# Order of the expert items, of the leading modulation units and of the router's products

## The edit

The items come in the order 4, 2, 3, 3, 3, 2, 3, 2 strips (before: 4, 2, 3, 3, 2, 3, 2, 3), so the loop holds two strips in place of three, with one more overflow level; the loop's hidden transposes still turn three strips. The leading units come in the order 0, 2, 1, 3, and the first norm is modulated in two halves; the products of TensorE ahead of the first mixer are reordered. The router computes ranks first, selects the first item's tokens from them, and then the counts; an exponential is run once ahead of it. The table that ranked the overflow is computed, so that the router's constants are 56 columns and OVER more instead of 304 and OVER more. The diff, without name and layout changes:

```diff
@@ -45,22 +45,23 @@
 
 
 STRIP = 32
-ITEM_STRIPS = (4, 2, 3, 3, 2, 3, 2, 3)
-ITEM_RANK = (0, 7, 1, 2, 6, 3, 5, 4)
+ITEM_STRIPS = (4, 2, 3, 3, 3, 2, 3, 2)
+ITEM_RANK = (0, 7, 1, 2, 3, 6, 4, 5)
 FIXED = NEXP - 1
-OVER_STRIPS = 3
+OVER_STRIPS = 2
 OVER_CAP = STRIP * OVER_STRIPS
-LEVELS = 2
+LEVELS = 3
+TURNED_STRIPS = 3
 OVER = 512 // (STRIP * min(ITEM_STRIPS) + 1)
 ITEMS = NEXP + OVER
 VIRT = NEXP * (1 + LEVELS)
-THREES = sum(1 for _n in ITEM_STRIPS[:FIXED] if _n == OVER_STRIPS)
+THREES = sum(1 for _n in ITEM_STRIPS[:FIXED] if _n == 3)
 OTHERS = FIXED - THREES
 
 
 def threes_before(i):
 
-    return sum(1 for n in ITEM_STRIPS[:i] if n == OVER_STRIPS)
+    return sum(1 for n in ITEM_STRIPS[:i] if n == 3)
 
 
 def strips_of(i):
@@ -152,7 +154,8 @@
 
 
 
-ADA_FIRST = 4
+ADA_LEAD = (0, 2, 1, 3)
+ADA_FIRST = len(ADA_LEAD)
 ADA_MIX = {6: 4, 22: 5, 24: 6, 26: 7, 28: 8, 30: 9}
 ADA_FF = {0: [(0, 10), (0, 11)]}
 for _n, (_k, _c) in enumerate([("gate", 1), ("gate", 2), ("down", 0), ("gate", 3), ("down", 1), ("gate", 4),
@@ -166,7 +169,7 @@
 def ada_before(phase, l, n):
 
     if phase == "mix" and l == 0:
-        return [(0, c) for c in range(ADA_FIRST)] if n == 0 else [(0, ADA_MIX[n])] if n in ADA_MIX else []
+        return [(0, c) for c in ADA_LEAD] if n == 0 else [(0, ADA_MIX[n])] if n in ADA_MIX else []
     if phase == "mix":
         return ADA_MIX1 if n == 0 else []
     return ADA_FF.get(n, [])
@@ -847,14 +850,14 @@
 
             keep_ada(0)
             keep_x()
-            keep_ada(1)
             act.wait_ge(x_kept, 4)
             for p in range(4):
                 square(p)
-            keep_ada(2)
+            keep_ada(1)
             keep_vectors(0)
             keep_vectors(1)
             norm_root(0)
+            keep_ada(2)
             keep_ada(3)
             for H in range(HALVES):
                 n = norm_before(H)
@@ -877,6 +880,7 @@
                         act.wait_ge(stored, 64)
             task(HALVES - 1)
             norm_root(3)
+            act.activation(small[:, 190:191], minus_half[:, :], ACT.Exp)
             act.wait_ge(stored, 64 * DEPTH)
             for n, b in enumerate(RES_BANKS):
                 t, half = res_part(n)
@@ -997,13 +1002,13 @@
                 dve.wait_ge(stat_done, n + 1)
                 ts(rstd, ps[:, 0, 0:256], 1.0 / D, EPS, ALU.mult, ALU.add).then_inc(ms_done, 1)
 
-            def norm_scale(n):
+            def norm_scale(n, k, count):
 
                 l, s = divmod(n, 2)
-                dve.wait_ge(mod_kept, (ADA_FIRST, 10, 16, 24)[n])
-                link(stt(scaleT[:, s, :, :], modT[:, l, 24 * s + 8:24 * s + 16, :], 1.0,
-                         vecT[:, l, V_N2 if s else V_N1:(V_N2 if s else V_N1) + 8].unsqueeze(2)
-                         .to_broadcast([P, 8, 2]), ALU.add, ALU.mult))
+                dve.wait_ge(mod_kept, (k // 2 + 2, 10, 16, 24)[n])
+                at = (V_N2 if s else V_N1) + k
+                link(stt(scaleT[:, s, k:k + count, :], modT[:, l, 24 * s + 8 + k:24 * s + 8 + k + count, :], 1.0,
+                         vecT[:, l, at:at + count].unsqueeze(2).to_broadcast([P, count, 2]), ALU.add, ALU.mult))
 
             def norm_unit(k):
 
@@ -1054,16 +1059,16 @@
                 for k in range(0, KT, 2):
                     ins = norm_unit(k)
                 link(ins)
-                for a in range(ADA_FIRST):
-                    keep_modulation(a)
-                norm_scale(0)
-                norm_modulate(0, 0)
-                for c_ in range(2):
-                    lo(0, c_)
-                for k in range(0, KT, 2):
-                    if k + 2 < KT:
-                        norm_modulate(0, k + 2)
-                    norm_lo(0, k)
+                for half in range(2):
+                    for a in (2 * half, 2 * half + 1):
+                        keep_modulation(a)
+                    norm_scale(0, 4 * half, 4)
+                    for k in (4 * half, 4 * half + 2):
+                        norm_modulate(0, k)
+                    for k in (4 * half, 4 * half + 2):
+                        if half == 0:
+                            lo(0, k // 2)
+                        norm_lo(0, k)
 
             def wide_col(a, n):
 
@@ -1426,38 +1431,44 @@
             link(tt(tq[:, 4:6], tq[:, 2:4], tq[:, 0:2], ALU.subtract))
             tt(mask, oh1, oh2, ALU.add).then_inc(mask_done, 1)
 
+            iota = consts[:, K_IOTA:K_IOTA + P]
+
+            def slots_of(dst, src, q, S, done):
+
+                rows = STRIP * S
+                for t in range(2):
+                    ins = ts(dst[:, t, 0:rows], iota[:, 0:rows], src[:, 0, t:t + 1], src[:, q, t:t + 1], ALU.is_equal,
+                             ALU.mult)
+                ins.then_inc(done, 1)
+
+            lead = vals[:, :, :, 0]
             dve.wait_ge(pair_exp, 1)
             link(ts(tq[:, 6:8], tq[:, 4:6], 1.0, None, ALU.add))
+            dve.wait_ge(pos_done, 1)
+            link(dve.tensor_copy(vals[:, 0, :, :], ps[:, 1, 0:16].rearrange("p (g e) -> p g e", g=2)))
+            slots_of(sel, lead, 1, strips_of(0), sel_done)
+
             link(dve.reciprocal(tq[:, 6:8], tq[:, 6:8]))
             link(tt(tq[:, 4:6], tq[:, 4:6], tq[:, 6:8], ALU.mult))
             tt(oh1, oh1, col(tq[:, 6:8]).to_broadcast([P, 2, 8]), ALU.mult)
             link(tt(oh2, oh2, col(tq[:, 4:6]).to_broadcast([P, 2, 8]), ALU.mult))
-            tt(vals[:, 2, :, :], oh1, oh2, ALU.add)
-
-            dve.wait_ge(pos_done, 1)
-            dve.tensor_copy(vals[:, 0, :, :], ps[:, 1, 0:16].rearrange("p (g e) -> p g e", g=2))
-            link(dve.tensor_copy(counts, ps[:, 1, 16:24]))
-
-            iota = consts[:, K_IOTA:K_IOTA + P]
+            link(tt(vals[:, 2, :, :], oh1, oh2, ALU.add))
+            slots_of(selg, lead, 2, strips_of(0), selg_done)
+            dve.wait_ge(counted, 1)
+            link(dve.tensor_copy(counts, ps[:, 3, 16:24]))
 
             def staged_select(n, src, S):
 
                 dve.tensor_copy(stage, src).then_inc(staged, 1)
-                dve.wait_ge(staged, n + 1)
-                rows = STRIP * S
-                for t in range(2):
-                    ts(sel[:, t, 0:rows], iota[:, 0:rows], stage[:, 0, t:t + 1], stage[:, 1, t:t + 1], ALU.is_equal,
-                       ALU.mult)
-                    ins = ts(selg[:, t, 0:rows], iota[:, 0:rows], stage[:, 0, t:t + 1], stage[:, 2, t:t + 1],
-                             ALU.is_equal, ALU.mult)
-                ins.then_inc(sel_done, 1)
+                dve.wait_ge(staged, n)
+                slots_of(sel, stage, 1, S, sel_done)
+                slots_of(selg, stage, 2, S, selg_done)
 
             def select(n, S):
 
                 staged_select(n, tab[:, :, :, n:n + 1].rearrange("p q t i -> p q (t i)") if isinstance(n, int) else
                               tab[:, :, :, bass.ds(n, 1)].rearrange("p q t i -> p q (t i)"), S)
 
-            staged_select(0, vals[:, :, :, 0], strips_of(0))
 
 
             def row(a):
@@ -1894,15 +1910,15 @@
             pe.wait_ge(cond_ready, 1)
             ada(0)
             turn_x()
+            turn_ada(0)
             ada(1)
-            turn_ada(0)
-            ada(2)
+            pe.wait_ge(setup, 2)
+            stat(0)
             turn_ada(1)
             pe.wait_ge(x_kept, 4)
             turn_vectors(0)
             turn_vectors(1)
-            pe.wait_ge(setup, 2)
-            stat(0)
+            ada(2)
             turn_ada(2)
             ada(3)
             turn_ada(3)
@@ -1952,15 +1968,14 @@
                         ins.then_inc(h2_turned, 1)
             pe.wait_ge(mask_done, 1)
             upper = consts[:, K_UP:K_UP + P]
-            mm(ps[:, 1, 0:8], upper, mask[:, 0, :], start=True, stop=True)
-            mm(ps[:, 1, 8:16], ones[:, :], mask[:, 0, :], start=True, stop=False)
-            mm(ps[:, 1, 8:16], upper, mask[:, 1, :], start=False, stop=True)
-            mm(ps[:, 1, 16:24], ones[:, :], mask[:, 0, :], start=True, stop=False)
-            mm(ps[:, 1, 16:24], ones[:, :], mask[:, 1, :], start=False, stop=True).then_inc(pos_done, 1)
+            mm(ps[:, 1, 0:16], upper, mask.rearrange("p t e -> p (t e)"), start=True, stop=False)
+            mm(ps[:, 1, 8:16], ones[:, :], mask[:, 0, :], start=False, stop=True).then_inc(pos_done, 1)
+            mm(ps[:, 3, 16:24], ones[:, :], mask[:, 0, :], start=True, stop=False)
+            mm(ps[:, 3, 16:24], ones[:, :], mask[:, 1, :], start=False, stop=True).then_inc(counted, 1)
 
 
             pe.wait_ge(h2_kept, 4)
-            def gather(n, S):
+            def gather(n, S, turned):
 
                 rows = STRIP * S
                 pe.wait_ge(sel_done, n)
@@ -1969,8 +1984,9 @@
                         ins = mm(ps[:, B_SIDE + k // 4, rows * (k % 4):rows * (k % 4) + rows],
                                  h2tok[:, t, P * k:P * k + P], sel[:, t, 0:rows], start=(t == 0), stop=(t == 1))
                 ins.then_inc(xe_t, 1)
+                pe.wait_ge(selg_done, n)
                 for t in range(2):
```

(53 more changed lines are left out.)

## The program it belongs to

```python
def moe_swiglu(h, w_router, w_g, w_u, w_d):
    shp = h.shape
    t = h.reshape(-1, D_MODEL)
    logits = (t @ w_router).astype(jnp.float32)
    top_v, top_i = lax.top_k(logits, TOP_K)
    top_w = jax.nn.softmax(top_v, axis=-1)
    gate = jnp.sum(jax.nn.one_hot(top_i, N_EXPERTS, dtype=jnp.float32) * top_w[..., None], axis=1).astype(h.dtype)
    out = jnp.zeros_like(t)
    for e in range(N_EXPERTS):
        out = out + gate[:, e:e + 1] * swiglu(t, w_g[e], w_u[e], w_d[e])
    return out.reshape(shp)

def trunk_layer(x, cvec, l, P, ctx):
    mod = (jax.nn.silu(cvec) @ P['w_ada'][l] + P['b_ada'][l]).reshape(cvec.shape[0], 1, 6, D_MODEL)
    shift1, scale1, gate1, shift2, scale2, gate2 = (mod[:, :, i] for i in range(6))
    h = rmsnorm(x, P['g_norm1'][l]) * (1 + scale1) + shift1
...
    x = x + gate1 * (jnp.sum(gates * proj, axis=2) @ P['w_o'][l])
    h2 = rmsnorm(x, P['g_norm2'][l]) * (1 + scale2) + shift2
    # even layer: f = swiglu(h2, ...), odd layer: f = moe_swiglu(h2, ...)
    x = x + gate2 * f
```

## Where the time went without the edit

| what | value |
|---|---|
| time, median of 3 runs | 1799.06 us (1798.27 to 1802.53) |
| profiled execution: time, span | 1798.53 us, 1796.7 us |
| TensorE matmuls busy | 1709.7 us (95%) |
| VectorE, ScalarE busy | 649.9 us (36%), 520.2 us (29%) |
| read from memory | 521.93 MB, 291 GB/s over the span |
| issued loads of up, gate and down weights of experts | 56 each: eight items of seven chunks |
| chain that ended last | PE 80%, DMA 9%, DVE 6%, ACT 2% |

### Profiler output for the unedited kernel

How to read it: one execution, slowest core, us unless ns; L and a number is a source line. 1 busy time by engine, 2 the same in 40 slices (tenths; PEclk the granted TensorE clock), 3 DMA queues, 4 the chain that set the end, 5 groups by cost and what they waited for, 6 DMA issues and landing times.

```text
span 1796.7 us, 31768 instructions
## 1 busy us (share of the span) xinstructions
PE 1709.7 (95%) x14239; PEld 1049.7 (58%) x14239; DVE 649.9 (36%) x1037; ACT 520.2 (29%) x828; POOL 90.8 (5%) x105
## 2 busy tenths in 40 slices
PE   4999998999999899999899999999999899988998
PEld 2899987989999789998433333333333333323333
DVE  3387676444444567776300021202112011120112
ACT  3445534433334445443100111112111121211211
POOL 3020041000000010031000000000000000000000
PEclk9999998999999999999899999999999999999999
DMA  9364587667765544456678899999999999999992
GB/s 352 124 241 148 189 295 246 226 247 281 275 235 182 190 147 147 141 179 226 256 288 301 313 394 400 401 398 396 399 399 401 399 398 397 395 399 398 396 397 109
DMA packets 208631, 525.71 MB, mean 293 GB/s; under 512 B 5204, under 2 KB 11554, under 8 KB 201328
## 3 DMA queue, kind: packets, MB, share of 16 engines
q1 hardware_dynamic: 206240, 519.68, 77.7%
q0 software_dynamic: 2256, 4.01, 0.9%
HBM read 521.93 MB, written 1.74 MB: 291 GB/s over the span
## 4 chain that ended last, share of the span: by engine, by line
PE 80%; DMA 9%; DVE 6%; ACT 2%; issue 1%; POOL 1%; SPq 1%; ACTq 0%; DVEq 0%; POOLq 0%
PE ps L2016 12%; PE ps L1573 11%; PE ps L1575 10%; PE ps L1574 10%; PE ps L2062 10%; DMA e_raw<-in_w_e_gate_dram 6%; PE ps L2003 5%; PE ps L2022 5%; PE ps L2010 4%; PE ps L1579 3%; DVE wlo L976 1%; PE ps L1637 1%; PE ps L2078 1%; DMA raw<-in_w_e_gate_dram 1%; PE ps L1969 1%; PE ps L2057 1%
## 5 line engine op out<-in xcount | busy, mean ns | idle before, releaser
L1573 PE MATMUL ps<-acts_hi,whi 128*128 128x256 f32 x1600 | 463.8, 290 | 21.1 <-DVE acts_lo L1025 7.0
L1574 PE MATMUL ps<-acts_lo,whi 128*128 128x256 f32 x1600 | 455.0, 284 | 0.0
L1575 PE MATMUL ps<-acts_hi,wlo 128*128 128x256 f32 x1600 | 454.9, 284 | 0.0
L1573 PEld LDWEIGHTS ps<-acts_hi,whi 128*128 128x128 f32 x1600 | 308.9, 193 | 41.0 <-issue 27.4
L976 DVE TENSOR_TENSOR wlo<-raw,whi 128x1024 fp32r<-128x1024 f32 (+1 forms) x220 | 264.9, 1245 | 177.3 <-ACT whi L647 177.2
L1574 PEld LDWEIGHTS ps<-acts_lo,whi 128*128 128x128 f32 x1600 | 309.3, 193 | 0.8 <-issue 0.7
L1575 PEld LDWEIGHTS ps<-acts_hi,wlo 128*128 128x128 f32 x1600 | 309.1, 193 | 0.0
L647 ACT ACTIVATE whi<-raw 128x1024 fp32r<-128x1024 f32 (+1 forms) x220 | 219.8, 1049 | 63.2 <-PE ps L1575 26.3
L2010 PE MATMUL ps<-e_raw,KTt 128*32 128x512 f32 x504 | 219.8, 592 | 2.8 <-DMA e_raw<-in_w_e_gate_dram 2.8
L2016 PE MATMUL ps<-e_raw,KTt 128*32 128x512 f32 x1464 | 214.3, 592 | 0.0
L1540 DVE TENSOR_TENSOR big<-ps,big 96x512 f32<-96x512 f32 x28 | 19.2, 687 | 381.8 <-ACT big L906 381.8
(11 more groups left out here) (309 smaller groups left out, 2020.4 us busy)
## 6 DMA issues: line engine op xcount, KB each, us to landing
e_raw<-in_w_e_up_dram SPq DMA_DIRECT2D x39, 2048.0 KB, 19.3
e_raw<-in_w_e_gate_dram SPq DMA_DIRECT2D x38, 2048.0 KB, 23.7
e_raw<-in_w_e_down_dram SPq DMA_DIRECT2D x37, 2048.0 KB, 19.3
raw<-in_w_ada_dram SPq DMA_DIRECT2D x24, 2048.0 KB, 8.1
raw<-in_w_in_dram SPq DMA_DIRECT2D x22, 2048.0 KB, 8.9
raw<-in_w_e_down_dram SPq DMA_DIRECT2D x19, 2048.0 KB, 19.1
raw<-in_w_e_gate_dram SPq DMA_DIRECT2D x18, 2048.0 KB, 23.4
raw<-in_w_e_up_dram SPq DMA_DIRECT2D x17, 2048.0 KB, 19.1
```

The lines of the kernel that those rows point to most:

```text
L1573: mm(out, a_hi, b_hi, start=start, stop=False, skip_group_check=shared)
L1574: mm(out, a_hi, b_lo, start=False, stop=False, skip_group_check=shared)
L1575: return mm(out, a_lo, b_hi, start=False, stop=stop, skip_group_check=shared)
```

## Expected

The prediction took the norm on the vector engine to bound the start and DMA the experts; 4 (start) + 2.8 (router) + 10 (item order) = 16.8 us off 1799 gave 1782 us, range 1773 to 1791.

## Timing with the edit

New time over old: 0.9912, so faster.

The kernel after took 1783.74 us (median of 4, 1783.04 to 1784.59); the kernel before took 1798.68 us beside it. The ratio is 0.9912 (95% interval 0.9899 to 0.9926): 14.9 us less. The profiled execution has a span of 1781.2 us, where that of before had 1796.7 us.

The account below looks back on a forecast made before the run.

Parts of the forecast that it names:

- 4 us at the start: Start: first dense matmul some 4 us earlier, as half the norm needs only two leading units; first mixer weights prevent more.
- 2.8 in the router: Ahead of the first gather: about 2.3 us from matmuls, copy, staging and selects that leave, 0.5 us from smaller constants load.
- 10 in the order of the items: Experts, bound by DMA: with two strips last, 14 us less, minus some 3 us for held-up loads; taken as 10 us.
- 10 us of work left after the loads: End of experts: with two strips last, the tensor engine waits for loads to the end, then has about 10 us left.
- 14 us saved: End of experts: 14 us less with two strips last; before, loads end at about 1762 us and tensor work at 1786.6.
- some 3 us lost again: Experts: some 3 us lost if three three-strip items in a row fill the nine slots and hold up the loads.
- all of this would carry on: Dense part: the start's some 4 us carries on, because the dense part keeps the tensor engine busy.
- The strongest way to slower: Experts: the run of three items stalls loads by 25 us, time becomes about 1807 us; chance of slower 0.03.

## Afterwards

### Why the prediction was right, and which of its terms were off

The forecast was 1782 us, 16.8 us off, from three terms: 4 us at the start, 2.8 in the router, 10 in the order of the items. The time was 1783.74 us, 14.9 off (15.5 by the spans of the profiled executions).

**The main cause: the strips of the last item.** The expert part is bound by its loads: from 1060 to 1750 us they run at 394 to 404 GB/s in the kernels before and after, whether TensorE is fully busy or idle for a tenth of a stretch. From the copy of the first gathered tokens to the end of the loads the kernel before took 895.0 us, the kernel after 895.8, and the one with the old order alone put back 894.2. So the order hardly moves the end of the loads; what it sets is how long TensorE works on afterwards. With three strips last it worked on for 23.5 us after the loads had ended (1761.9 to 1785.4), with two strips last for 14.0 us (1757.4 to 1771.4). With the old order alone put back the kernel took 1793.07 us; with a run of three three-strip items but three strips last 1793.71 us; with two strips last and no such run 1782.8 us. Of what differs between these orders, the strips of the last item sort the times. The last of these kernels shows the limit of the account: its loads were held up by about 5 us ahead of the last item and took 899.0 us, and 2.8 us less of work behind them made up for part of that.

TensorE reads 96% busy in the profile of after and 95% before, and yet it is not what bounds this part. Nor do its waits tell the time: kernels with 12.4 and 16.1 us of waits for weights took 1783.74 and 1782.8 us, kernels with 21.1 and 23.7 us took 1793.07 and 1793.71. The Trainium skill warns of the first number ("Perfetto Trace Analysis", Identifying the Most-Contended Engine): the busy share of matmuls is no good measure of how close TensorE is to its roofline. No run here measures that distance; what the traces show is that the share moved by one point while the span fell by 15.5 us.

**The size of that term.** The sum took 10 us of work left after the loads, 14 us saved, and some 3 us lost again as three three-strip items in a row fill the slots. Measured were 14.0 us left, 9.5 us saved, and about 0.8 us lost. The loss is read so: TensorE led by 5.3 us when the experts began, and the loads ended only 4.5 us earlier. A part that the prediction didn't have, 1.5 us, came from the finish: with two strips the last result needs two copies, with three strips four copies and an addition, and from the first copy to the end of the span it took 9.7 us where it had been 11.3. Together 9.5 + 1.5 - 0.8 = 10.2 us, near 10 because the errors cancel, which is luck. The saving was over-sized at both ends. Before, TensorE worked on until 1785.4 us and not 1786.6, the time of a later copy. After, 14.0 us were left and not 10. Of these 4 us the clock explains about 1.7: from the last gate and up products to its end TensorE took 20.4 us at 0.83 of its clock in 1750 to 1760 us, and 18.7 us in the kernel with two strips last and no run of three, where it had its full clock. For the rest no run shows which part was missed; the gather for a next pass of the loop stands in the work left too, with 3.8 us (L1984).

**The start.** That the first dense matmul would come some 4 us earlier, kept from more by the first mixer weights, was right: 38.08 us in place of 42.54, and the chain leads through those weights until 34.98. That all of this would carry on, since the dense part keeps TensorE busy, is the step that failed: 4.08 us were left at the first mixer result and 2.52 us at the norm ahead of the router. With the start put back alone, the first gathered tokens came 2.8 us later and the span was 3.0 us longer. The missing 1.5 us is what falls of the granted clock took and gave on the way (last section).

**The router.** Forecast 2.8 us; from the norm sums to the first gathered tokens the lead grew from 2.52 to 5.29 us, by 2.8. Of it, 0.4 is the wait for the constants that is gone. The other 2.4 come with the products, copies and selects that left the way to the first gather; no run put the router alone back.

**The strongest way to slower** asked for loads held up by 25 us in the run of three items. In 1300 to 1500 us they ran at 394 GB/s, 1% under the 398 beside it: it did not come.

### What to carry to other kernels

Where loads bound a stage and all items need loads of the same size, the order of the items hardly moves the end of the loads, as long as it does not hold them up, and sets the work that is left behind them: put the item with the least work per load last. A wait that vanishes in the middle of such a stage need not win anything; read the end of the loads and the end of the work after them, not the sum of the waits. A gain early in a kernel is to be followed through marks along the way, since it may shrink before it reaches the end.

### What the runs showed of the hardware

A lead of 4 us did not travel as a constant: it went from 4.1 to 2.7 us between 270 and 290 us. These are windows of the same stretch of the dense part, first of the kernel after, then of the kernel before, then of the kernel with the old order of items alone put back, which has the code of after there (PEclk, the granted clock as a share of 2.4 GHz, is the third number from the end):

```profile
261.00:271.00 10.00, 8.08 (x51) 6.68 (x44) 7.05 (x8) 4.15 (x6) 4.30 (x4) 0.83 0.62 211
```

```profile
265.00:275.00 10.00, 8.07 (x65) 6.65 (x55) 7.08 (x8) 4.16 (x6) 4.30 (x4) 1.00 0.61 212
```

```profile
263.00:273.00 10.00, 8.07 (x61) 7.38 (x62) 7.05 (x11) 4.90 (x7) 4.12 (x4) 1.00 0.66 215
```

TensorE is busy for the same 8.1 of 10 us in all three, with gaps between, and only in the first does its granted clock fall, to 0.83 of 2.4 GHz in the mean: part of the time at 1.2 GHz. From the first mixer result to the end of that layer's mixers the kernel after took 240.0 us and the one with the start put back 240.2 us, while the kernel before and the one with the old order took 238.6 us. So the same gaps cost about 1.4 us or nothing, and two kernels that differ by a few microseconds in their start can differ by this much again later. Which of the two comes was not tried. In layer 1 it went the other way round: the kernel before fell to 0.79 at 655 to 660 us, the kernel after did not, and the lead was back at 4.0 us until the gaps near 815 us. There the kernel after fell to 0.66 and the kernel before did not:

```profile
811.00:816.00 5.00, 4.12 (x21) 3.92 (x22) 2.79 (x3) 3.26 (x4) 0.39 (x1) 0.66 0.00 0
```

```profile
815.00:820.00 5.00, 4.12 (x33) 3.92 (x34) 2.88 (x4) 3.29 (x5) 0.42 (x1) 1.00 0.00 0
```

Ahead of the router the lead was then 2.5 us.

At the end the same shows behind waits for loads: in the last item TensorE idles and its clock is 0.76 in 1720 to 1740 us and 0.83 in 1750 to 1760 us. The Trainium skill describes this ("TensorE: Matmul & The Clock Gate", HAM oscillation): waits for loads between bursts of matmuls let the clock fall back, so that each burst begins slow. The traces agree in part. In the kernel after, behind a wait of 1.77 us, the last gate and up products took 8.7 us (1751.07 to 1759.78), where sixteen steps of 0.43 us, as between the later ones of them, make 6.9 us at the full clock. In the kernel with two strips last and no run of three, the same products took 7.0 us (1753.96 to 1760.96) behind a wait of 2.60 us: there the longer wait cost nothing of the clock.
